# Output products by token tiles, and norms and residual on token-major tiles, in a two-layer stream step

**Profiler page.** One profiled execution on the slowest core, in us unless ns is written; L12 is line 12 of the kernel. 1 busy time (PEld: TensorE's weight loads), 2 busy tenths in 40 slices (PEclk: granted clock), 3 DMA queues, 4 the chain that ended last, 5 costly groups with the idle time before them and its releaser, 6 DMA issues.

```text
span 3283.8 us, 45414 instructions
## 1 busy us (share of the span) xinstructions
PE 3084.1 (94%) x18477; PEld 2923.8 (89%) x18477; DVE 1243.2 (38%) x1551; ACT 709.4 (22%) x1211; POOL 953.2 (29%) x509
## 2 busy tenths in 40 slices
PE   6999898989999999998999978878989999999998
PEld 6999887969999999997899945566969999999998
DVE  4100165153333333335331057855153333333335
ACT  4111254140000000002210057744140000000003
POOL 2333100333333333332232322200333333333331
PEclk8999788999999999998999979998989999999999
DMA  4122312201111111111212321046201111111111
GB/s 157 40 75 63 94 39 61 100 26 41 43 45 39 45 38 45 38 45 33 90 49 80 98 79 40 1 159 221 96 26 46 39 45 38 45 38 45 38 45 65
DMA packets 243953, 200.92 MB, mean 61 GB/s; under 512 B 8657, under 2 KB 210798, under 8 KB 243330
## 3 DMA queue, kind: packets, MB, share of 16 engines
q1 hardware_dynamic: 194402, 147.93, 14.4%
q10 hardware_dynamic: 49440, 51.46, 4.6%
HBM read 166.30 MB, written 33.06 MB: 61 GB/s over the span
## 4 chain that ended last, share of the span: by engine, by line
PE 84%; DVE 7%; issue 3%; ACT 3%; ACTq 1%; DMA 1%; DVEq 0%; POOLq 0%; POOL 0%; SPq 0%
PE PS L1747 25%; PE PS L1751 24%; PE PS L1753 24%; PE PS L1184 1%; PE PS L1138 1%; DVE XLO L2208 1%; DVE P L1404 1%; PE PS L1218 1%; DVE F L2215 1%; DVE F L2219 1%; PE PS L529 1%; PE PS L1843 1%; ACT P L1293 1%; PE PS L1168 1%; PE PS L543 1%
## 5 line engine op out<-in xcount | busy, mean ns | idle before, releaser
L1747 PE MATMUL PS<-XHI,WHI 128*128 128x384 f32 x3672 | 850.0, 339 | 71.0 <-DVE XLO L2208 43.4
L1685 POOL TENSOR_TENSOR WHI<-WRAW,ZERO 128x1024 fp32r<-128x1024 f32 x197 | 374.1, 1899 | 1764.7 <-PE PS L1747 1709.1
L1753 PE MATMUL PS<-XHI,WLO 128*128 128x384 f32 x3672 | 840.1, 336 | 0.0
L1751 PE MATMUL PS<-XLO,WHI 128*128 128x384 f32 x3672 | 840.1, 336 | 0.0
L1747 PEld LDWEIGHTS PS<-XHI,WHI 128*128 128x128 f32 x3672 | 655.7, 190 | 93.2 <-issue 53.4
L1751 PEld LDWEIGHTS PS<-XLO,WHI 128*128 128x128 f32 x3672 | 660.9, 189 | 0.0
L1753 PEld LDWEIGHTS PS<-XHI,WLO 128*128 128x128 f32 x3672 | 660.3, 189 | 0.0
L1687 POOL TENSOR_TENSOR WLO<-WRAW,WHI 128x1024 fp32r<-128x1024 f32 x197 | 491.0, 2492 | 30.3 <-issue 6.9
L2286 DVE TENSOR_TENSOR F<-F,PS 128x1152 f32<-128x1152 f32 x176 | 238.3, 1354 | 278.3 <-PE PS L1753 278.1
L2071 ACT ACTIVATE HHI<-HF 128x1152 fp32r<-128x1152 f32 x44 | 51.6, 1172 | 990.4 <-DVEq L2267 990.4
L1747 PE MATMUL PS<-HHI,WHI 128*128 128x384 f32 x1056 | 244.4, 339 | 5.3 <-DVE HLO L2269 5.3
(11 more groups left out here) (302 smaller groups left out, 2434.2 us busy)
## 6 DMA issues: line engine op xcount, KB each, us to landing
WRAW<-in_ffn_w_in_dram SPq DMA_DIRECT2D x88, 512.0 KB, 3.8
WRAW<-in_ffn_w_out_dram SPq DMA_DIRECT2D x44, 512.0 KB, 3.6
KC<-in_cache_k_dram SPq DMA_DIRECT2D x16, 1024.0 KB, 9.3
VC<-in_cache_v_dram SPq DMA_DIRECT2D x16, 1024.0 KB, 6.3
WRAW<-in_mlstm_w_in_dram SPq DMA_DIRECT2D x24, 512.0 KB, 3.9
xs_scratch<-F ACTq DMA_DIRECT2D x2, 4608.0 KB, 13.2
F<-xs_scratch ACTq DMA_DIRECT2D x2, 4608.0 KB, 13.7
WRAW<-in_kv_w_dram SPq DMA_DIRECT2D x16, 512.0 KB, 4.0
```

Source lines behind the costliest of these rows:

```text
L1685: pool.tensor_tensor(WHI[par][:, :, :], WRAW[par][:, :, :], bc(bc(ZERO[:, 0], KT), P), ALU.add)
L1747: mm = pe.matmul(out[:, c, :], wh, rhs_hi[:, chunk(c)], start=first, stop=False)
L1751: pe.matmul(out[:, c, :], wh, rhs_lo[:, chunk(c)], start=False, stop=False)
L1753: mm = pe.matmul(out[:, c, :], wl, rhs_hi[:, chunk(c)], start=False, stop=last)
```

**Old kernel.**

- time, median of 3: 3269.75 us (3268.48 to 3277.77)
- span of the profiled execution: 3283.8 us
- TensorE busy: 3084.1 us, 94%
- VectorE busy: 1243.2 us, 38%
- ScalarE busy: 709.4 us, 22%
- GpSimd busy: 953.2 us, 29%
- chain that ended last: PE 84%, DVE 7%, issue 3%, ACT 3%

**Computes.**

```python
for layer in range(DEPTH):
    h = _rmsnorm(x, norm_g[layer, 0])
    if layer < N_A:
        h, state = _mlstm_mixer(h, ...)          # q, k, v, o, gates; chunks; then @ w_out
    else:
        kv = _rmsnorm(x, kv_g) @ kv_w            # shared keys and values, of the same x
        h = _diff_mixer(h, k_all, v_all, ...)    # queries, attention, then @ w_o
    x = x + _rmsnorm(h, norm_g[layer, 1])
    h = _swiglu(_rmsnorm(x, norm_g[layer, 2]), ffn_w_in[layer], ffn_w_out[layer])
    x = x + _rmsnorm(h, norm_g[layer, 3])

def _swiglu(xn, w_in, w_out):
    gu = xn @ w_in
    return (jax.nn.silu(gu[..., :FFN_HIDDEN]) * gu[..., FFN_HIDDEN:]) @ w_out
```

**Modification.** The output products (out_m, out_a, and the feed-forward ones) now hold 128 tokens of the activations stationary and stream 512 weight columns: a block of two weight units takes 6 groups (3 groups of three token tiles, for each half of the output columns) of 18 matmuls, where it took 8 groups of 18 over 384 columns. The result is thus token-major (F1T, 9 tiles of 128 tokens by 1024), and so are the norms and the residual: squares are summed along the free axis by ScalarE, roots are made for three tiles at a time, gains come as rows broadcast over the partitions, and the stream is kept in DRAM (xr_scratch) and in seven slots XIN. The normed tiles are transposed by TensorE into two banks, from which ScalarE takes XHI and VectorE XLO. The first two units of the next stage are computed by chunks of 384 tokens as soon as these are turned. The roots are no longer multiplied in behind the products, so the gate goes from PSUM to ScalarE directly, and the output needs no transposes at the end. The first norm, and the norm for the shared keys and values, take the same way.

The core of the diff; of rewritten functions mostly the new lines are shown:

```diff
-GROUPS = {"norm_in": 1, "gates": 1, "q_m": 4, "k_m": 4, "v_m": 8, "o_m": 8, "out_m": 8,
-          "post0": 1, "ffn0": 12 * FG, "post1": 1, "q_a": 8, "k_a": 8, "v_a": 8,
-          "out_a": 8, "post2": 1, "ffn1": 12 * FG, "post3": 1}
+GROUPS = {"gates": 1, "q_m": 4, "k_m": 4, "v_m": 8, "o_m": 8, "out_m": 24, "ffn0": 10 * FG,
+          "q_a": 8, "k_a": 8, "v_a": 8, "out_a": 24, "ffn1": 10 * FG}
...
+            def turn_x(build, src, t, signals=False):
+                for h in range(2):
+                    n = halves(build, t) + h
+                    if h == 0:
+                        pe.wait_ge(xn_ready, n // 2 + 1)
+                    if n >= 2:
+                        pe.wait_ge(xn_lo, n - 1)
+                    for k in range(4):
+                        mm = pe.transpose(PS[:, 6 + h, k * P:(k + 1) * P], src[:, (4 * h + k) * P:(4 * h + k + 1) * P], ident)
+                        if signals and h == 0 and k == 0:
+                            mm.then_inc(unit_free, 1)
+                    mm.then_inc(xn_turned, 1)
+            def unit_chunk(build, u, o, c, signals):
+                if c == 0:
+                    pe.wait_ge(w_split, u + 3)
+                    free_wait(o)
+                pe.wait_ge(xn_lo, halves(build, 3 * c + 3))
+                out = G(o)[:, c, :]
+                for k in range(KT):
+                    wh, wl = WHI[u % 2][:, k, :], WLO[u % 2][:, k, :]
+                    mm = pe.matmul(out, wh, XHI[:, k, chunk(c)], start=k == 0, stop=False)
+                    if signals and k == 0:
+                        mm.then_inc(unit_free, 1)
+                    pe.matmul(out, wh, XLO[:, k, chunk(c)], start=False, stop=False)
+                    mm = pe.matmul(out, wl, XHI[:, k, chunk(c)], start=False, stop=k == KT - 1)
+                if c == NC - 1:
+                    mm.then_inc(group_ready, 1)
+            def first_two(build, u, o, src, early):
+                for t in range(3):
+                    turn_x(build, src(t), t, t == 0)
+                for c in range(NC):
+                    after = range(3 * c + 3, 3 * c + 6) if c < NC - 1 else ()
+                    unit_chunk(build, u, o, c, False)
+                    if early:
+                        for t in list(after)[:1]:
+                            turn_x(build, src(t), t)
+                    unit_chunk(build, u + 1, o + 1, c, c == NC - 1)
+                    for t in list(after)[1 if early else 0:]:
+                        turn_x(build, src(t), t)
...
+            def part(o, par, tg, k, hi, lo, signals=False):
+                wh, wl = wide_weights(WHI, par, k), wide_weights(WLO, par, k)
+                for n in range(3):
+                    out, t = GW(o)[:, n, :], tile(3 * tg + n)
+                    mm = pe.matmul(out, hi[:, t], wh, start=k == 0, stop=False)
+                    if signals and n == 0:
                         mm.then_inc(unit_free, 1)
+                    pe.matmul(out, hi[:, t], wl, start=False, stop=False)
+                    mm = pe.matmul(out, lo[:, t], wh, start=False, stop=k == 1)
+                return mm
...
+            def tokens_out(u, par, o, step, i, hi, lo, ready):
+                for j in range(2):
+                    pe.wait_ge(w_split, u + j + 3)
+                    for tg in range(NTG):
+                        o_ = o + 3 * j + tg
+                        for k in range(2):
+                            if j == 0 and tg == 0:
+                                ready(k)
+                            if k == 0:
+                                free_wait(o_, step, i)
+                            mm = part(o_, par[j], tg, k, hi(k), lo(k), tg == 0 and k == 0)
+                        mm.then_inc(group_ready, 1)
+            def last_tokens_out(u, o, hi, lo, ready):
+                for tg in range(NTG):
+                    order = [(0, 0), (1, 0), (0, 1), (1, 1)] if tg == 0 else [(0, 0), (0, 1), (1, 0), (1, 1)]
+                    for j, k in order:
+                        if tg == 0 and j == 0:
+                            ready(k)
+                        if tg == 0 and k == 0:
+                            pe.wait_ge(w_split, u + j + 3)
+                        if k == 0:
+                            free_wait(o + 2 * tg + j)
+                        mm = part(o + 2 * tg + j, (u + j) % 2, tg, k, hi(k), lo(k), k == 0 and (tg, j) in ((0, 0), (NTG - 1, 1)))
+                        if k == 1:
+                            mm.then_inc(group_ready, 1)
...
+            first_two("in", 0, 0, lambda t: XIN[x_slot("in", t)], True)
             linear("q_m", begun=1)
             linear("k_m")
-            values("v_m", 0)
+            values("v_m", 0, VT)
             linear("o_m")
             mlstm_pe(pe)
-            linear("out_m", 1)
-            norm_sum("post0", ACC, SQ[1])
-            ffn("ffn0", 2, "pre0")
-            norm_sum("post1", ACCX, SQX[1])
-            first_two(U0["q_a"], G0["q_a"], 3, "pre1")
+            out_rows("out_m", 0)
+            ffn("ffn0", "post0")
+            first_two("post1", U0["q_a"], G0["q_a"], lambda t: F1T[:, t, :], False)
             linear("q_a", begun=2)
-            values("k_a", UNITS["v_m"], 4, VTA)
-            values("v_a", UNITS["v_m"] + UNITS["k_a"], None, VTA)
+            first_two("kv", U0["k_a"], G0["k_a"], lambda t: XIN[x_slot("kv", t)], True)
+            values("k_a", UNITS["v_m"], VTA, True)
+            values("v_a", UNITS["v_m"] + UNITS["k_a"], VTA)
             attention_pe(pe)
-            linear("out_a", 5)
-            norm_sum("post2", ACC, SQ[1])
-            ffn("ffn1", 6, "pre2")
-            store_y_pe(pe)
+            out_rows("out_a", 1)
+            ffn("ffn1", "post2")
...
+            def root(ss, c, signal):
+                cc = slice(3 * c, 3 * c + 3)
+                act.activation(ss[:, cc], ss[:, cc], ACT.Ln, bias=EPSC[:, 0:1], scale=1.0 / D)
                 act.drain()
+                act.activation(ss[:, cc], ss[:, cc], ACT.Exp, scale=-0.5)
+                act.drain().then_inc(signal, 1)
+            def post_squares(q, c):
+                act.wait_ge(o_added, NTG * q + c + 1)
+                for t in range(3 * c, 3 * c + 3):
+                    act.activation(JUNKX[:, :], F1T[:, t, :], ACT.Square, accum_out=SSA[:, t:t + 1])
+                    act.drain()
+                root(SSA, c, post_rstd)
+            def pre_squares(q, c):
+                for t in range(3 * c, 3 * c + 3):
+                    act.wait_ge(xp_ready, NT * q + t + 1)
+                    act.activation(JUNKX[:, :], XIN[t % XS_N][:, :], ACT.Square, accum_out=SSB[:, t:t + 1])
+                    act.drain()
+                root(SSB, c, pre_rstd)
+            def high_turned(build, t):
+                for h in range(2):
+                    act.wait_ge(xn_turned, halves(build, t) + h + 1)
+                    act.activation(XHI[:, 4 * h:4 * h + 4, tile(t)], PS[:, 6 + h, :].rearrange("p (k t) -> p k t", k=4), ACT.Copy
+                                   ).then_inc(xn_hi, 1)
+            def boundary(q, build):
+                post_squares(q, 0)
+                pre_squares(q, 0)
+                post_squares(q, 1)
+                for t in range(3):
+                    high_turned(build, t)
+                late_loads(build)
+                post_squares(q, 2)
+                pre_squares(q, 1)
+                for t in range(3, 6):
+                    high_turned(build, t)
+                pre_squares(q, 2)
+                for t in range(6, 9):
+                    high_turned(build, t)
...
+            def add_out(o, tg, j, first=False):
+                dve.wait_ge(group_ready, o + 1)
+                f = out_part(tg, j)
+                if first:
+                    return dve.tensor_copy(f, GW(o)).then_inc(group_free[o % 2], 1)
+                return dve.tensor_tensor(f, f, GW(o), ALU.add).then_inc(group_free[o % 2], 1)
...
+            def new_x(q, phase, t):
+                if t % 3 == 0:
+                    dve.wait_ge(post_rstd, NTG * q + t // 3 + 1)
+                if t == 0:
+                    dve.wait_ge(g_landed, 16 * {"post0": 3, "post1": 5, "post2": 8, "post3": 9}[phase])
+                s = x_slot(phase, t)
+                y = F1T[:, t, :]
+                dve.scalar_tensor_tensor(y, y, SSA[:, t:t + 1], G1[:, :], ALU.mult, ALU.mult)
+                dve.wait_ge(xin_landed[s], 16 * x_count(phase, t))
+                dve.drain()
+                dve.tensor_tensor(XIN[s][:, :], XIN[s][:, :], y, ALU.add).then_inc(xp_ready, 1)
+            def normed(rows, phase, t, dst):
+                dve.wait_ge(pre_rstd, rows + t // 3 + 1)
+                s = x_slot(phase, t)
+                dve.scalar_tensor_tensor(dst, XIN[s][:, :], SSB[:, t:t + 1], G2[:, :], ALU.mult, ALU.mult
+                                         ).then_inc(xn_ready, 1)
+            def low_turned(build, t):
+                for h in range(2):
+                    dve.wait_ge(xn_hi, halves(build, t) + h + 1)
```

(82 more changed lines are left out.)

653 lines of the change are left out of this document (216 added, 437 removed).

**Effect.** Change in run time: +2.9%.

The changed kernel takes 3363.98 us (median of 4 runs, 3360.12 to 3376.08) against 3270.39 us for the kernel before in the same comparison (3268.48 to 3277.77): a ratio of 1.029, 95% interval 1.0268 to 1.0312. It is 2.9% slower, 94 us.

What follows compares the result with a forecast made beforehand. TensorE, busy for 94% of the span, was taken to bound the kernel. From 3270 us, +63 for boundaries, +13 for the key/value norm and -16 for output products gave 3330 us; likeliest 3325, range 3270 to 3375.

Steps and rivals of the forecast that it cites:

- the boundaries: Three norm boundaries between stages: a serial chain by chunks takes 74 us against 53, +21 each, +63 us for three.
- the output products: Output blocks, 144 matmuls over 384 columns becoming 108 over 512: 0.9 us saved a block, at most 26; -16 us taken.
- The price by single instructions: Boundary chain: VectorE steps near 1.28 us at 1024 wide, lows 0.69, ScalarE table loads 1.28 us each.
- The 8.4 us for the last chunk: Boundary end: after the last lows at 66 us, the last chunk of both units needs another 8.4, giving 74 us.
- Keys and values: Shared key/value norm: input was ready-made, now nine tiles are turned; 72 transposes cost 9.6 us, with bank hand-over some +13.
- Start and end: Kernel start and the store at the end: about even, with fewer dependent steps but later copies and more roots.
- the strongest way to the other side: Whole kernel: VectorE and ScalarE overlap better, boundaries cost nothing extra, full 26 us saved, 3257 us; chance of faster 0.13.

**Why the prediction was right, and what it missed.**

- **The time.** I forecast 3325 us, between 3270 and 3375, and slower with a chance of 0.80. Measured were 3364 us, 94 more than before where I had given 55. The main cause is the new boundary: three of them take 80 us each instead of 53 to 58, 75 us together, as a chain by chunks had to. That the boundary waits for the other engines and is not set by TensorE's own work is shown by taking the roots alone off ScalarE: 3323 us, with each boundary 12 us shorter. VectorE's part is read from the trace (TensorE's waits there end with VectorE's tiles) and was not isolated. The 39 us more than forecast are the boundaries (75 instead of 63), the start (10 instead of 0) and the output products (-2 instead of -16), with 5 us by which the forecast lay below its own sum of 3330.
- **The boundary, traced.** I had followed the issue order and said that the three chunks become ready 22, 44 and 66 us behind the output product and that the end is at 74. They start at 23.3, 46.8 and 69.0, and the end is at 80.1. The price by single instructions, 1.28 us for a step of 1024 columns, 0.69 for one of 512, 1.28 for a table load, held. The 8.4 us for the last chunk did not: it takes 10.7 to 11.0, since TensorE, which had only turned tiles, gets its lower clock (12 to 15 matmuls 320 ns apart, then 173). I had priced it at the pace of a busy stretch. The first two chunks are slow in the same way, which costs nothing: where products that nothing reads, put in TensorE's waits, kept the first one at the full level (8.6 us), the second still started 46 us behind the output product. Of the second boundary of before I had taken 53 us and it took 58.
- **Keys and values.** I gave +13 us for nine tiles turned anew, and nothing for this norm as it was before. The stretch from the queries to the attention is 11.9 us longer, but by two errors that cancel: leaving the norm out of the changed kernel saves 25 us (24 in this stretch), so turning costs nearly twice what I gave, and before it had cost about 12. That the sum came out was luck.
- **Start and end.** I took them as even. The end is (0.6 us less), the start, put at nothing, is not: 9.6 us more up to the end of the input projections. There VectorE norms the second chunk of tiles ahead of the lows of the first, so TensorE waits 13.5 us with one tile turned. With ScalarE's and GpSimd's part of that order changed the start still took 379 us; with VectorE's changed too it took 363.5, 7.8 us less than before the change.
- **The output products, the term that was mis-sized.** I took -16 us for 30 blocks, from 0.9 us a block and 26 at most. That was wrongly worked out: 36 matmuls fewer at my 16 ns are 0.6 us a block and 17 at most, and the strongest way to the other side, 3257 us, would have been 3266. The remainder over streaming does go by the matmul and not by its columns: over XHI 384 columns take 173 ns and 512 take 227, 13 over streaming in both. Over the hidden values the pace was 176 before and 229 after. From the first to the last output product a feed-forward stretch is 7.5 us shorter, 0.7 a block, 15 us for 22 blocks. The two whole stretches are 20.8 us shorter; the other 6 us lie in front, where the kernel before stood 2.7 us behind the spread of the root and then ran eight to ten matmuls at the low clock. But the two mixer products lost 8.8 and 9.7 us, for waits that I had not looked for: VectorE made all eight splits ahead of its first copy out of PSUM (3.7 and 4.5 us), and the last weight unit was wanted 9 matmuls after its buffer came free (2.7 us). Mending both gave 12 us by the median time and 17.6 by the two stretches (the median mixes executions with the short and the long mLSTM stretch). The net of the whole term was -2 us.
- **The strongest way to the other side**, that the engines overlap and the boundaries cost nothing more, did not happen, and reordering alone does not bring it: interleaving VectorE's steps gave nothing in time (3365 us), and putting ScalarE's high parts first cost 19 us.
- **What was left to gain.** Roots on GpSimd, interleaving, a tile turned early, mended output products, the gain for keys and values folded into its weights, the start reordered and the buffers of the hidden values shifted by 64 bytes gave 3255 us, 0.46% under the kernel before (interval 0.28 to 0.64%). Its boundaries still take 65 us, 7 to 12 more than before, so the token-major layout pays only with what the other parts add; how much of these other parts would help the kernel before was not tried. Its own matmuls over the hidden values ran at 176 ns where others of that width take 173, so a better place of these buffers might be worth something there as well.

**What to carry to other kernels.**

When norms are moved from one pass over all tokens to passes by chunk, every fixed cost in them (two table loads, a root, a hand-over between engines) is paid once for each chunk and can stand in the chain: write out the chain over all engines in their issue order, with the durations that the trace has, and price TensorE at its low clock where it has only short work between waits and its matmuls end the chain (the last chunk here took 11 us instead of 8.4). A wait at the head of a chain may be removed and come back larger at its next link, so try such changes alone and read all waits behind them. And when a stretch changes its length while its waits stay, look at the addresses as well as the code. Where a stretch of the same code has two lengths, compare executions of the same length before a few us are read from medians.

**What the hardware showed that I had not expected.**

- Moving the feed-forward buffers by 32 bytes in SBUF, and nothing else in the program, made the 512-column matmuls that take HHI and HLO as stationary operands start about 233 ns after each other instead of 229, and moving them by 64 bytes 227 ns (one execution of each, and both feed-forward stretches in each agree). That is 807.6 against 801.1 and 800.7 us for a feed-forward stretch, 13 us for the kernel. Which of the buffers moved counts, and whether it is a matter of TensorE's reads or of the other engines' beside them, was not told apart.
- The 13 ns over the streaming time of a matmul at 2.4 GHz (384 columns of XHI: 173 ns instead of 160; 512 beside XHI: 227 instead of 213) are the same for both widths. The Trainium skill has a remainder of 2.5 ns for back-to-back matmuls (TensorE: Matmul & The Clock Gate, section "Wait — 56ns, not 53.3ns?"). In these float32r products, with a load of the stationary tile for every matmul (17235 of each), it is 13; the measurement decides here.
- 44 products that nothing reads, put in TensorE's wait ahead of a boundary's first turned tile, brought the clock to its full level (1.00) and did not always keep it there: in the first boundary, with 22 more such products behind the first tile and transposes that wait for each other behind these, it fell to 0.50 with the last turned tile, and the chunk took 10.4 us, as without them. In the third boundary, with the same instructions, it was 1.00 during the last two tiles and the chunk took 8.6 us. The Trainium skill (TensorE: Matmul & The Clock Gate, section "What's actually happening") says that activity releases the throttle; the trace agrees for the 44 products, and what decided between the two boundaries was not found.
- The mLSTM stretch, the same code in all these kernels, took either 176 to 181 or 194 to 195 us in the profiled execution of each, with a granted clock of 0.88 to 0.93 or of 0.82 in it. The times of a single kernel fall into two groups some 15 us apart too (before: 14 of 17 at 3266 to 3273 us, three at 3281 to 3283), so it seems to change from one execution to the next. What decides it was not found.
